# FFN up projection as three products of rounded operands, with panels split ahead of TensorE

### What is the reference?

```python
def first_block(...):
    ...
    x = x + mod[:, 2, None] * mix_x
    h2 = modulate(rmsnorm(x, g_ffn[l]), mod[:, 3, None], mod[:, 4, None])
    x = x + mod[:, 5, None] * swiglu(h2, w_up[l], w_down[l])
    return rmsnorm(x, g_final)

D_FF = -(-8 * D_MODEL // (3 * 256)) * 256   # 2816
def second_block(...):
    ...
        mod = c_act @ mod_w[l] + mod_b[l]
```

### What was edited?

The up projection is computed from rounded operands. Its normalized input is split into `h_split` (rounded by ScalarE, remainder by VectorE). Each up panel is split into `wd_split` (the two buffers of the down projection): ScalarE rounds it (`hi_up`), VectorE forms the remainder (`lo_up`). TensorE makes three products for each former one (`up`). An up panel's ring slot is now freed by VectorE's remainder, no longer by TensorE's last product. The panels before the norm of this part are split during the residual addition. Of the 16 modulation panels of the up projection five move into the down projection, one behind every second of its first ten panels. The first two `w_down` panels are split in the last round of the up projection. Nothing else of what is computed moves.

```diff
@@ -253,9 +253,8 @@
             return queries + [((a["peer_u"][l], a["peer_v"][l]), 2 * PAIRS, None, 0)]

 
-        UP_MODS = [2 if n % 2 == 0 and n < 10 else 1 for n in range(FT // 2)]
-
         V_MODS, V_FROM = 24, 4
+        DOWN_MODS = 5
         SECTIONS = ([(a["w_mod"], 8, "mod_acc", 1)]
                     + [(a["w_in"], 1, "proj", 2), (a["w_mod"], 2, "mod_acc", 1)] * 4
                     + [(a["w_in"], 1, "proj", 4), (a["w_mod"], 2, "mod_acc", 1)] * 2
@@ -265,8 +264,9 @@
                     + [(a["w_pab"], 1, "proj", 4), (a["mod_w0"], 1, "mod_acc", 1)] * 4
                     + [(a["w_o"], 1, "proj", 2), (a["mod_w0"], 1, "mod_acc", 1)] * 2
                     + [(a["w_o"], 2, "proj", 2)]
-                    + [x for n in range(FT // 2) for x in ((a["w_up"], 2, "proj", 2), (a["mod_w0"], UP_MODS[n], "mod_acc", 1))]
-                    + [(a["w_down"], FT // 2, "rows", 1)]
+                    + [(a["w_up"], 2, "up_lo", 1), (a["mod_w0"], 1, "mod_acc", 1)] * (FT // 2)
+                    + [(a["w_down"], 2, "rows", 1), (a["mod_w0"], 1, "mod_acc", 1)] * DOWN_MODS
+                    + [(a["w_down"], FT // 2 - 2 * DOWN_MODS, "rows", 1)]
                     + [(a["gla_qk"], 1, "proj", 2), (a["kv_mod"], 1, "mod_acc", 1)] * 4
                     + [(a["gla_v"], 1, "proj", 2), (a["kv_mod"], 1, "mod_acc", 1)] * 4
                     + [(a["gla_og"], 4, "proj", 2), (a["gla_out"], 4, "proj", 2)]
@@ -275,8 +275,10 @@
                        (a["swa_q"], 4, "proj", 2), (a["swa_out"], 4, "proj", 2)]
                     + peer_sections(1))

-        DOWN, n = [], 0
+        UP, DOWN, n = [], [], 0
         for dram, panels, signal, _ in SECTIONS:
+            if dram is a["w_up"]:
+                UP += range(n, n + panels)
             if dram is a["w_down"]:
                 DOWN += range(n, n + panels)
             n += panels if signal is not None else 0
@@ -284,7 +286,7 @@
         LOADS_BEFORE, PROJ_BEFORE, loads, n = [], [], [0, 0], 0
         projs = 0
         for _, panels, signal, per in SECTIONS:
-            projs += panels * per * (signal == "proj") + 2 * PAIRS * (signal is None)
+            projs += panels * (2 if signal == "up_lo" else per * (signal == "proj")) + 2 * PAIRS * (signal is None)
             if signal is None:
                 LOADS_BEFORE.append(list(loads))
                 PROJ_BEFORE.append(projs - 2 * PAIRS)
@@ -333,7 +335,7 @@
             sync.dma_start(ctxT[:, :, :], a["ctxT"]).then_inc(sems["ctx_in"], 16)
             sync.dma_start(xT[:, :, :], a["xT"]).then_inc(sems["x_in"], 16)
             n, freed, layer = 0, [], 0
-            total = {"proj": 0, "mod_acc": 0, "rows": 0}
+            total = {"proj": 0, "mod_acc": 0, "rows": 0, "up_lo": 0}
             at = {}

             def load(src):
@@ -353,6 +355,8 @@
                     at[id(dram)] = k0 + panels
                     for k in range(panels):
                         total[signal] += per
+                        if signal == "up_lo":
+                            total["proj"] += 2
                         freed.append((signal, total[signal]))
                         load(dram[k0 + k])
                     continue
@@ -820,9 +824,31 @@
                     mod_between(1 if n < 2 else 0)

             norm(hT)
+
+            def up(p):
+
+                w = wd_split[:, p % 2, :, :].rearrange("p s (k c) -> p s k c", k=KT)
+                for j in range(2):
+                    bank = ring_bank()
+                    for a_, b_ in ((0, 0), (0, 1), (1, 0)):
+                        if j == 0 and a_ + b_ == 0:
+                            pe.wait_ge(sems["up_hi"], 2 * p + 2)
+                        if j == 0 and a_ == 1:
+                            pe.wait_ge(sems["up_lo"], p + 1)
+                        for k in range(KT):
+                            if p == j == a_ == 0:
+                                fresh(k, 1, "h_lo" if b_ else "h")
+                            last = mm(bank[:, 0:T], w[:, a_, k, j * P:(j + 1) * P], h_split[:, b_, k, :],
+                                      start=(k == 0 and a_ + b_ == 0), stop=(k == KT - 1 and a_ == 1))
+                    last.then_inc(sems["proj"], 1)
+                e.skip(f"loaded{panel[0] % RING}", 16)
+                panel[0] += 1
+
             for n in range(FT // 2):
-                proj_cols(2, lambda k: hT[:, k, :], T, first=(n == 0))
-                mod_between(UP_MODS[n])
+                up(2 * n)
+                up(2 * n + 1)
+                mod_between(1)
+
             def down(n, j, d, a_, b_):

                 w = wd_split[:, n % 2, a_, :].rearrange("p (j d) -> p j d", j=2)
@@ -841,8 +867,8 @@
                         for d in range(KT):
                             last = down(n, j, d, a_, b_)
                 last.then_inc(sems["rows"], 1)
-                if n == 0:
-                    mod_between(0)
+                mod_between(n % 2 if n < 2 * DOWN_MODS else 0)
+            mod_between(0)
             next_panel()
             pe.wait_ge(sems["hf_lo"], FT // 2)
             pe.wait_ge(sems["wd_hi"], FT)
@@ -1289,7 +1315,23 @@
             e.tiles("turn", 4)
             x_tiles(4)
             e.tiles("proj", 16)
-            norm(xT, hT, 24, "proj")
+
+            def hi_up(p):
+
+                m = UP[p]
+                act.wait_ge(sems[f"loaded{m % RING}"], 16 * (m // RING + 1))
+                for j in range(2):
+                    half = slice(j * D, (j + 1) * D)
+                    A(wd_split[:, p % 2, 0, half], slot(m)[:, half], ACT.Copy).then_inc(sems["up_hi"], 1)
+
+            act.wait_ge(sems["merged"], 1)
+            hi_up(0)
+            hi_up(1)
+            squares(xT, hT, "proj")
+            std_root()
+            for k in range(KT):
+                act.wait_ge(sems["hs"], e.more("hs"))
+                A(h_split[:, 0, k, :], hT2[:, k, :], ACT.Identity, bias=modc[:, 24 + k:25 + k]).then_inc(sems["h"], 1)
             sil = M2["sil"].rearrange("p (b j t) -> p b j t", b=2, j=2)
             hf = kt(M2["hf"], FT)

@@ -1306,15 +1348,22 @@
                     A(wd_split[:, n % 2, 0, half], slot(m)[:, half], ACT.Copy).then_inc(sems["wd_hi"], 1)

             for n in range(FT // 2):
-                if n >= 2:
-
-                    act.wait_ge(*e.tile_out(5))
-                    hf_hi(n - 2)
                 for j in range(2):
                     evac("proj", sil[:, n % 2, j, :], ACT.Silu)
+                if n + 1 < FT // 2:
+                    hi_up(2 * n + 2)
+                else:
+                    hi_down(0)
+                if n >= 2:
+
+                    act.wait_ge(*e.tile_out(7))
+                    hf_hi(n - 2)
                 e.tiles("proj", 2)
-            for n in range(2):
-                hi_down(n)
+                act.wait_ge(sems["proj"], e.seen["proj"])
+                if n + 1 < FT // 2:
+                    hi_up(2 * n + 3)
+                else:
+                    hi_down(1)
             act.wait_ge(*e.tile_out(5))
             hf_hi(FT // 2 - 2)
             act.wait_ge(*e.tile_out(1))
@@ -1534,13 +1583,15 @@
                 if not shift:
                     ins.then_inc(sems["h"], KT)

-            def residual(name, gate, mods_behind=()):
+            def residual(name, gate, mods_behind=(), also={}):
                 for k in range(KT):
                     bank, free = ring_tile(name)
                     STT(xT[:, k, :], bank[:, 0:T], modc[:, gate + k:gate + k + 1], xT[:, k, :], MUL, ADD).then_inc(free, 1)
                     if k in mods_behind:
                         used(1)
                         mod_between(1, 16)
+                    if k in also:
+                        also[k]()
                 dve.wait_ge(*e.tile_out())

             lins = [0, 0]
@@ -2013,10 +2064,23 @@
                 if k % 4 == 3:
                     used(1)
                     mod_between(1, 16)
-            residual("proj", 16, (1, 3))
+
+            def lo_up(p):
+
+                for j in range(2):
+                    half = slice(j * D, (j + 1) * D)
+                    dve.wait_ge(sems["up_hi"], 2 * p + j + 1)
+                    ins = TT(wd_split[:, p % 2, 1, half], slot(UP[p])[:, half], wd_split[:, p % 2, 0, half].bitcast(f32), SUB)
+                ins.then_inc(sems["up_lo"], 1)
+
+            residual("proj", 16, (1, 3), {5: lambda: lo_up(0), 6: lambda: lo_up(1)})
             used(2)
             make_gain(0, 32, V("g_ffn"))
-            norm(xT, hT, gain[:, 0, :], True)
+            norm(xT, hT2, gain[:, 0, :], True)
+            for k in range(KT):
+                dve.wait_ge(sems["h"], 2 * KT + k + 1)
+                STT(h_split[:, 1, k, :], hT2[:, k, :], modc[:, 24 + k:25 + k], h_split[:, 0, k, :].bitcast(f32), ADD, SUB
+                    ).then_inc(sems["h_lo"], 1)
             hf = kt(M2["hf"], FT)
             sil = M2["sil"].rearrange("p (b j t) -> p b j t", b=2, j=2)

@@ -2035,21 +2099,29 @@
                        ).then_inc(sems["wd_lo"], 1)

```

(18 more changed lines are left out.)

### Where does the old version spend its time?

How to read it: one execution, slowest core, us unless ns; L and a number is a source line. 1 busy time by engine, 2 the same in 40 slices (tenths; PEclk the granted TensorE clock), 3 DMA queues, 4 the chain that set the end, 5 groups by cost and what they waited for, 6 DMA issues and landing times.

```text
span 2689.0 us, 41687 instructions
## 1 busy us (share of the span) xinstructions
PE 2592.3 (96%) x15364; PEld 2292.7 (85%) x15364; DVE 1712.9 (64%) x3475; ACT 1172.9 (44%) x2355; POOL 3.5 (0%) x10
## 2 busy tenths in 40 slices
PE   8999999999998999999999998999999999999997
PEld 4587888897888999999888887778999999888886
DVE  3662644446438977786688875536996777555554
ACT  2322010133212557775444444231447777455544
POOL 0000000000000000000000000000000000000000
PEclk9999999998999999999999999779999999999999
DMA  6562557654432554444677764212454444555553
GB/s 254 190 232 92 205 191 258 247 181 174 145 131 101 187 176 142 142 142 157 226 276 279 281 233 147 79 63 96 158 186 157 142 142 142 172 192 198 188 195 118
DMA packets 65345, 471.60 MB, mean 175 GB/s; under 512 B 7296, under 2 KB 7552, under 8 KB 8240
## 3 DMA queue, kind: packets, MB, share of 16 engines
q1 hardware_dynamic: 64656, 467.85, 49.8%
q10 hardware_dynamic: 272, 1.05, 0.1%
q0 software_dynamic: 272, 0.69, 0.1%
HBM read 468.51 MB, written 1.05 MB: 175 GB/s over the span
## 4 chain that ended last, share of the span: by engine, by line
PE 91%; DVE 6%; DMA 1%; ACT 1%; issue 1%; SPq 0%; DVEq 0%; ACTq 0%
PE bank L677 26%; PE bank L637 25%; PE bank L499 16%; PE bank L649 4%; PE bank L743 3%; PE bank L829 2%; PE bank L509 2%; PE bank L935 2%; DVE macc L1498 1%; PE bank L483 1%; PE bank L445 1%; PE bank L892 1%; PE bank L515 1%; DMA ring<-in_peer_u 1%; PE bank L741 1%
## 5 line engine op out<-in xcount | busy, mean ns | idle before, releaser
L637 PE MATMUL bank<-h_split,t_split 128*128 128x256 f32 x6144 | 778.0, 286 | 16.2 <-DVE t_split L1727 14.5
L637 PEld LDWEIGHTS bank<-h_split,t_split 128*128 128x128 f32 x6144 | 752.0, 193 | 18.2 <-DVE t_split L1727 15.6
L1727 DVE TENSOR_TENSOR t_split<-ring,t_split 128x1024 fp32r<-128x1024 f32 x512 | 624.3, 1221 | 174.4 <-ACT t_split L1093 173.0
L677 PE MATMUL bank<-t_split,w_split 128*128 128x512 f32 x3072 | 707.3, 391 | 3.6 <-ACT w_split L1166 3.6
L677 PEld LDWEIGHTS bank<-t_split,w_split 128*128 128x128 f32 x3072 | 577.0, 189 | 123.8 <-ACT t_split L1164 4.0
L1164 ACT ACTIVATE t_split<-ring 128x1024 fp32r<-128x1024 f32 x256 | 271.6, 1061 | 357.1 <-PE bank L677 287.6
L1093 ACT ACTIVATE t_split<-ring 128x1024 fp32r<-128x1024 f32 x256 | 270.9, 1059 | 308.9 <-PE bank L637 279.9
L1030 ACT ACTIVATE arena<-bank 128x256 f32<-128x256 f32 (+2 forms) x160 | 64.4, 405 | 488.5 <-PE bank L499 296.4
L1785 DVE TENSOR_TENSOR w_split<-arena,w_split 128x256 fp32r<-128x256 f32 x256 | 108.8, 425 | 225.2 <-ACT w_split L1166 225.1
L499 PE MATMUL bank<-H,ring 128*128 128x256 f32 (+1 forms) x960 | 245.9, 418 | 6.3 <-ACT H L1049 4.0
L499 PE MATMUL bank<-arena,ring 128*128 128x256 f32 x1024 | 229.6, 384 | 12.2 <-ACT arena L1049 7.9
(11 more groups left out here) (290 smaller groups left out, 2331.4 us busy)
## 6 DMA issues: line engine op xcount, KB each, us to landing
ring<-in_peer_u SPq DMA_DIRECT2D x128, 1024.0 KB, 4.9
ring<-in_peer_v SPq DMA_DIRECT2D x128, 1024.0 KB, 4.9
ring<-in_w_mod SPq DMA_DIRECT2D x24, 1024.0 KB, 5.0
ring<-in_mod_w SPq DMA_DIRECT2D x24, 1024.0 KB, 5.0
arena<-in_mod_w SPq DMA_DIRECT2D x24, 1024.0 KB, 6.5
ring<-in_w_in SPq DMA_DIRECT2D x22, 1024.0 KB, 4.9
ring<-in_w_up SPq DMA_DIRECT2D x22, 1024.0 KB, 5.0
ring<-in_peer_wq SPq DMA_DIRECT2D x16, 1024.0 KB, 4.9
```

What stands on the lines that cost most here:

```text
L637: last = mm(bank[:, 0:T], u[:, a_, k, :], h_split[:, b_, k, :], start=(k == 0 and a_ + b_ == 0), stop=(k == KT - 1 and a_ == 1))
L677: last = mm(BK[2 * tt + hf][:, :], w_split[:, j, a_, tt * P:(tt + 1) * P], t_split[:, j, b_, hf * 512:(hf + 1) * 512], start=(first and a_ ...
L1727: TT(t_split[:, j, 1, :].rearrange("p (k c) -> p k c", k=KT), ring[:, r, :].rearrange(view, k=KT, j=2)[:, j], t_split[:, j, 0, :].rearrang ...
```

### How fast was the old version?

| | |
|---|---|
| median of 3 runs | 2688.95 us (2678.29 to 2694.11) |
| the profiled execution | 2690.75 us |
| its span in the trace | 2689.0 us |
| TensorE busy (matmul) | 2592.3 us, 96% of the span |
| TensorE busy (weight load) | 2292.7 us, 85% |
| VectorE busy | 1712.9 us, 64% |
| ScalarE busy | 1172.9 us, 44% |
| mean granted TensorE clock | 0.974 |
| DMA | 471.60 MB, mean 175 GB/s |

### Did it help?

Change in run time: +0.41%.

| | before | after |
|---|---|---|
| median of seven runs | 2688.95 us | 2700.5 us |
| range | 2678.29 to 2694.11 us | 2699.16 to 2701.3 us |
| ratio after / before | | 1.0041, 95% interval 1.0025 to 1.0056 |
| profiled execution's own time / its span | 2690.75 / 2689.0 us | 2701.07 / 2699.3 us |
| TensorE matmul busy | 2592.3 us | 2578.9 us |

The changed kernel is slower by 0.4%, 11.55 us between the medians. The other 1.3 us of the two spans' difference lie in code that is the same in both.

A forecast was written before the change was run, and what follows sets the result against it. TensorE bounded the kernel before; the four-slot ring would eat its gain. Start about 4 us, eight rounds of 16.7 us, first down product 12 us late, then 4 and 2 us: plus 18 us, 2707 us, range 2690 to 2722.

The forecast's parts named there:

- 11.54 us for 96 rounded products: Up projection: two panels become 96 rounded products of 0.120 us, 11.54 us in place of 13.92 us.
- The rival of the prediction, loads far enough ahead: Up projection: loads run ahead, the round is TensorE's 11.9 us, kernel about 2662 us; faster was given 0.10.
- plus 18 us forecast: Whole change: 12 us late at the first down product, then about 4 and 2 us in the down projection.
- 541.09 us for the first product of the down projection: Kernel before: the down projection's first product taken at 541.09 us, 167.5 us after the up projection's start at 373.57.
- 12 us in the up projection and 6 in the down projection: First down product at 553 us, 12 us late; then second panel's remainder about 4 us and five modulation turns 2.
- The round: 16.7 us forecast: Up projection: modulation 3.9, load 5.0, rounding 1.06, remainders 2.44, `hf` work at most 1.9, remainders 2.44, in series.
- The multiplications and the remainder of `hf`: Link of the up projection's round on VectorE: four times 256 columns, at most 1.9 us.
- the remainder of its second panel: Down projection: the second panel's remainder waits behind the last modulation, costing about 4 us.
- five turns of modulation sums: Down projection: the five modulation turns moved there cost 2 us.
- The gain from splitting the first `w_down` panels ahead: Step to the down projection: splitting w_down ahead would alone give about 5 us.
- The start: Up projection: about 4 us for eight remainders of h, first pair to 389 us, third pair starts at 405.
- The wait for `w_down` after the last round: After the rounds end at 539 us, modulation and load again before the first down product at 553 us.

### Why was the prediction right in the mechanism, and where its sum was off?

**The main cause, shown.** The up projection was changed from f32 products to three rounded ones. That made TensorE's work shorter and the kernel slower, 2688.95 to 2700.5 us, because a ring slot is now freed and filled again inside each round, in series with VectorE's work. Two weight panels and one modulation panel take turns in a ring of four slots, so the first weight panel of a pair waits for the slot of a modulation panel; VectorE frees that slot only after all splits of its round; and the split of the newly loaded panel is the first thing VectorE does in the next round. In the trace each of these links starts when the one before it ends: load 4.93 us, rounding 1.07, remainders 2.4, multiplications and the remainder of `hf` 1.2, remainders 2.4, modulation 3.9. With handoffs the round shown takes 15.88 us, where TensorE alone had needed 14.5 us from pair to pair before. With VectorE's modulation moved one round ahead, and no work removed, a round fell to 11.65 us and the kernel to 2655.7 us, 1.2% under the kernel before (interval 0.9 to 1.6%).

**TensorE's gain was there, and it was sized nearly right.** The prediction gave 11.54 us for 96 rounded products; they take 11.31 us when nothing holds them up (0.118 us each; 32 f32 products took 13.92 us, 0.435 us each, both at a granted clock of 1.00). The Trainium skill, "FP8 and Floating Point Precision", section "TensorE Precision Notes", gives true FP32 as four passes through the array. The trace is near that: one f32 product costs 0.435 / 0.118 = 3.7 rounded ones, so three products still save a fifth.

**The rival of the prediction, loads far enough ahead, did not happen, but its price was close.** It gave 2662 us for a round set by TensorE; the run with the modulation ahead took 2655.7 us.

**That TensorE's work no longer mattered was tested.** With one of the three products left out, 42 us of work at 0.12 us a product, the kernel took 2697.89 us, 2.6 us less; TensorE's waits for VectorE in the up projection grew from 26.4 to 55.1 us.

**That the modulation counts in full was tested.** With six of its eight operations left out (2.9 us) a round fell from 15.85 to 12.93 us on average and the kernel to 2668.26 us.

**The sum was too large: plus 18 us forecast, 11.55 us measured between the medians and 9.0 us between the two profiles, from the first product of the up projection to VectorE's first use of the down projection.** One reading beneath it was wrong. The prediction took 541.09 us for the first product of the down projection before the change. That product came at 535.13 us; after 16 products TensorE waited 3.80 us for VectorE's remainder of the first panel, and 541.09 us is the end of that wait. TensorE before, window 530 to 552 us:

```profile
535.13 2.16 PE L829 MATMUL bank<-hf_split,wd_split 128*128 128x256 f32 x16
541.09 6.56 PE L829 MATMUL bank<-hf_split,wd_split 128*128 128x256 f32 x32 [3.80 <-DVE wd_split L2034]
```

The sum of 18 us stands whichever product is taken, but its parts don't: 12 us in the up projection and 6 in the down projection become 18 and 0 when both kernels are counted from the true first product of the down projection. Measured in this way the up projection takes 172.7 us in place of 161.6 (551.77 - 379.10 and 535.13 - 373.57), plus 11.1, and the down projection up to VectorE's first use of it 64.1 us in place of 66.3 (615.9 - 551.77 and 601.4 - 535.13), minus 2.2. TensorE after, windows 405 to 425 and 536 to 575 us, and VectorE, window 480 to 620 us:

```profile
411.95 13.06 PE L841 MATMUL bank<-h_split,wd_split 128*128 128x256 f32 x96 [4.68 <-DVE arena L2110]
538.71 12.86 PE L841 MATMUL bank<-h_split,wd_split 128*128 128x256 f32 x96 [2.36 <-DVE arena L2110]
551.77 5.99 PE L855 MATMUL bank<-hf_split,wd_split 128*128 128x256 f32 x48
559.23 0.61 PE L473 MATMUL bank<-con,macc 128*128 128x1 f32 x4 [1.47 <-DVE macc L1547]
559.70 12.16 PE L855 MATMUL bank<-hf_split,wd_split 128*128 128x256 f32 x96
560.30 2.35 DVE L2098 TENSOR_TENSOR wd_split<-ring,wd_split 128x1024 fp32r<-128x1024 f32 x2
```

Two terms were mis-sized, by 6.8 and 2.2 us, together the 9.0 us between forecast and trace (the smaller differences of the other terms cancel):

- The round: 16.7 us forecast, 15.85 us measured. The multiplications and the remainder of `hf` were set at four operations of 0.485 us, 1.9 us; they advance the chain by 0.67 + 0.48 us. So from the start of the third pair to that of the last pass 126.8 us (411.95 to 538.71 us), not 133.6.
- The down projection: 4 us were forecast for the remainder of its second panel, formed behind the last modulation. That remainder (560.30 us) held nothing up: the products of the second panel start at 559.70 us and run on without a gap. What TensorE waits for there is the sum of that modulation, which it has to turn, 1.47 us. The other 2 us, for five turns of modulation sums, were right (0.34 us each).

The gain from splitting the first `w_down` panels ahead, about 5 us by the prediction, came: the wait of 3.80 us is gone, and so are the slow products behind it (32 in 6.56 us before, 48 in 5.99 us after).

The start came out as forecast, with one cause not priced: the third pair was to start 31.8 us after the first product, of which about 4 us for the eight remainders of the normalized input, and it started 32.9 us after it (379.10 to 411.95 us). The first 96 products took 16.65 us, 5.3 us more than without hold-up, and the granted clock was 0.50 over 383 to 387 us; how the 5.3 us divide between remainders and clock is not shown. The wait for `w_down` after the last round held too: 14 us forecast from the start of the last pair to the first down product, 13.1 us measured (538.71 to 551.77 us).

**Direction and size.** The prediction gave "slower" 0.70, "same" 0.20 and a likeliest loss of 0.67% (2707 us). The loss is 0.41% (0.25 to 0.56%): the direction came, clear of zero, with a little over 60% of the size.

**What stays open.** The two profiles reach the first product of the up projection 5.5 us apart, though the chain up to there has the same work of TensorE in both, and 4.2 us of that are gone again by the end. One place is seen: from 170 to 180 us the clock granted is 1.00 in the profile before and 0.66 in the one after. Whether the change bears on that in any way wasn't tried; the three further runs reach the same point at 372.7 to 375.2 us, between the two.

### What carries over to other kernels?

When a buffer's release moves from one engine to another, write down the circle release, load, use, next release, and add up its links: if each must end before the next begins, its sum is the period, whatever the bound engine's work. In this kernel the order of releases mattered more than the work: doing a side job of the same length one round earlier freed its slot a round earlier and turned a loss of 0.4% into a gain of 1.2%. A wait of the bound engine that names a cheap operation (here the emptying of a bank) is to be followed back until a transfer or a full circle appears. And check that the first record of a stretch in a merged chain is the first one of its operation: here 16 products lay before it.

### What did the runs show of the hardware?

- Waits of a few microseconds went with a lower clock. With waits of 2.9 us on average in the rounds the granted clock was 0.89 over 443 to 491 us, with waits of 5.5 us (one of the three products left out) it was 0.79, and without waits (the modulation one round ahead) 1.00 over 447.5 to 505.5 us. Within one round of the changed kernel, behind a wait of 4.07 us, it was 0.50 (1.2 GHz) over 443.2 to 445.9 us and 1.00 (2.4 GHz) over 446.1 to 455.9 us, and the 96 products took 12.75 us in place of 11.31. In these rounds that cost nothing, since TensorE waited for VectorE anyway.
- The first 1 MB load of a round, issued with two others behind it, landed after 4.7 to 5.0 us in nine of ten rounds and after 5.41 us in one; the second, issued about 0.4 us behind the first, needed 8.29 us in one round. The Trainium skill, "DMA: Bandwidth & Descriptors", section "Anatomy of one DMA — SWDGE (gpsimd) path", fits a transfer issued from GpSimd as 2.0 us plus its bytes at 436 GB/s; for 1 MB that would be an estimate of 4.4 us. The trace's 4.93 us, on SyncE's queue, is near it, and no run here issues a load of this size from GpSimd. In a circle like this one the whole of the load counts.
